# Bf16 copies of the FFN weights with padded rows in DRAM, and a new order of steps in two stages

## What was changed

Both bf16 tensors get 32 spare elements at the end of each row of 2048 or 1024, so that neighbouring rows no longer touch in memory. The amount of data is the same. The step times of both stages are replaced by others; the number of steps and what each one does stay. The two places where the `w_ffn_in` block is copied, and the load of the FFN, get the flattened form of the same access.

```diff
-    w_ffn_in_h = nc.dram_tensor("w_ffn_in_h", [22, 128, 8, 2, 128], BF16, kind="Internal").ap()
-    w_ffn_out_h = nc.dram_tensor("w_ffn_out_h", [22, 128, D], BF16, kind="Internal").ap()
+    w_ffn_in_h = nc.dram_tensor("w_ffn_in_h", [22, 128, 2048 + 32], BF16, kind="Internal").ap()[:, :, 0:2048]
+    w_ffn_out_h = nc.dram_tensor("w_ffn_out_h", [22, 128, D + 32], BF16, kind="Internal").ap()[:, :, 0:D]
...
-                e.dma(w_ffn_in_h[k], w_ffn_in[k]).then_inc(*c_in.up(k))
+                e.dma(w_ffn_in_h[k], w_ffn_in[k].rearrange("p k u c -> p (k u c)")).then_inc(*c_in.up(k))
...
-                    e.dma(wfi[nb % 3][:, :, :, :], w_ffn_in_h[j]).then_inc(*f_wfi[nb % 3].up(nb))
+                    e.dma(wfi[nb % 3][:, :, :, :].rearrange("p k u c -> p (k u c)"), w_ffn_in_h[j]).then_inc(*f_wfi[nb % 3].up(nb))
```

and of the tables, among others:

```diff
-    "A8": (-24.6, -23.4, -15.5, -14.7, -11.5, -11.4, -10.6, -10.2, -8.9, -8.4),
+    "A8": (-34.4, -28.4, -20.9, -20.1, -18.0, -16.9, -16.0, -15.8, -14.7, -11.0),
-    "K": (-6.0, -0.9, 6.5, 8.9, 10.4),
-    "K_at": -25.6,
+    "K": (-3.2, 1.9, 7.6, 10.0, 11.5),
+    "K_at": -27.2,
-    "G": (-63.0, -57.6, -50.2),
+    "G": (-63.0, -59.2, -51.5),
-    "sample_E": -8.6,
+    "sample_E": -5.2,
-    "N_at": -117.3,
-    "N_pitch": 10.4,
+    "N_at": -113.1,
+    "N_pitch": 12.9,
-    "pe": {'L': {2: 1.2}, 'R': {0: 0.8, 1: 0.6}, 'G': {1: 1.8}},
+    "pe": {'L': {2: 1.2}, 'R': {0: 0.8, 1: 0.6}, 'G': {1: 1.8}, 'B': {1: 4.0}},
```

More of the change, by code:

```diff
@@ L265 @@
     "period": 28.0,
-    "A": (0.0, 2.3, 5.8, 9.9, 12.5, 13.9, 17.4, 19.9, 23.2, 24.4),
-    "B": (0.1, 3.1, 8.3, 8.7, 11.6, 13.6),
-    "M": (0.1, 3.4, 4.7, 7.1, 9.2, 11.7),
+    "A": (0.0, 2.7, 5.8, 9.9, 12.5, 13.9, 17.4, 19.9, 23.2, 24.4),
+    "B": (0.1, 3.1, 8.3, 8.7, 11.6, 13.5),
+    "M": (0.1, 3.4, 4.7, 7.1, 9.2, 12.2),
     "M_at": 4.6,
     "M_pitch": 14.6,
-    "A8": (-24.6, -23.4, -15.5, -14.7, -11.5, -11.4, -10.6, -10.2, -8.9, -8.4),
+    "A8": (-34.4, -28.4, -20.9, -20.1, -18.0, -16.9, -16.0, -15.8, -14.7, -11.0),
     "A8_at": -31.4,
-    "K": (-6.0, -0.9, 6.5, 8.9, 10.4),
-    "K_at": -25.6,
[L275 to L279, removed]
+    "K": (-3.2, 1.9, 7.6, 10.0, 11.5),
+    "K_at": -27.2,
+    "a": (1.0, 16.0),
+    "a_at": -8.9,
+    "q": (-4.7,),
+    "q_at": -4.0,
+    "G": (0.0, 3.9),
     "G_at": 2.2,
@@ L282 @@
     "H": (0.1, 3.6),
-    "H_at": 68.0,
+    "H_at": 67.5,
     "H_pitch": 6.6,
@@ L287 @@
     "k_pitch": 5.5,
-    "v": (0.9,),
+    "v": (0.4,),
     "v_at": 187.1,
     "v_pitch": 3.9,
-    "g": (-3.7,),
+    "g": (-3.6,),
     "g_at": 2.5,
-    "ge": (-12.1, 7.0, 9.1, 13.8),
+    "ge": (-16.9, -1.1, 1.0, 5.7),
     "ge_at": 53.2,
     "h": (-0.2,),
-    "h_at": 67.0,
-    "he": (6.1, 9.3, 10.0, 11.8),
+    "h_at": 66.9,
+    "he": (3.7, 6.9, 7.6, 14.0),
     "he_at": 116.7,
-    "m": (-3.8, 2.8, 4.3, 5.2),
-    "m_at": 174.1,
-    "ve": (-0.9,),
+    "m": (-3.8, 3.9, 4.2, 5.2),
+    "m_at": 174.3,
+    "ve": (-1.2,),
     "ve_at": 223.6,
-    "x": (7.7, 9.5),
-    "x_at": 230.2,
+    "x": (8.9, 10.7),
+    "x_at": 231.9,
     "x_pitch": 2.4,
-    "w": (5.1,),
+    "w": (5.4,),
     "w_at": 220.0,
@@ L310 @@
     "pe": {},
-    "act": {'B': {1: 1.9, 2: 1.4, 4: 0.1, 0: 0.6, 5: 0.3}, 'M': {4: 0.5}, 'G': {0: 0.2}},
+    "act": {'B': {1: 1.9, 2: 1.4, 4: 0.1, 0: 0.6, 5: 0.3}, 'M': {4: 0.5}, 'G': {0: 0.2}, 'H': {0: 0.8}},
     "dve": {'A': {3: 0.9}},
@@ L316 @@
     "period": 66.0,
-    "L": (0.0, 5.9, 11.8, 15.8, 19.9, 31.2, 32.5, 36.9, 42.5, 47.2, 54.9, 57.2, 67.1),
-    "R": (67.5, 72.1, 79.8, 92.1, 98.6, 117.3, 123.1, 130.9),
-    "G": (-63.0, -57.6, -50.2),
[L320 to L327, removed]
+    "L": (0.0, 5.9, 11.8, 15.8, 19.9, 31.2, 32.5, 36.9, 42.5, 47.7, 54.9, 57.2, 67.1),
+    "R": (67.5, 73.4, 79.8, 92.1, 98.6, 117.3, 123.1, 130.9),
+    "G": (-63.0, -59.2, -51.5),
+    "A": (-73.3, -66.4, -64.4, -62.1, -55.7, -50.8, -50.7, -50.0, -46.5, -36.1, -31.3, -27.0, -23.3),
+    "P": (-20.2, -15.8, -11.2, 0.2),
+    "B": (-91.4, -81.2),
+    "E": (-80.0, -74.4),
+    "W": (495.1, 509.0),
+    "sample_L": 4.6,
+    "sample_R": -1.4,
+    "sample_G": 0.3,
     "sample_A": -0.2,
-    "sample_P": 0.2,
+    "sample_P": 0.4,
     "sample_B": -0.2,
-    "sample_E": -8.6,
-    "N": (-5.5, -0.5, 2.9, 6.2, 7.9),
-    "N_at": -117.3,
-    "N_pitch": 10.4,
+    "sample_E": -5.2,
+    "N": (-5.5, -0.5, 2.2, 6.2, 8.2),
+    "N_at": -113.1,
+    "N_pitch": 12.9,
     "N2_at": -65.2,
     "N2_pitch": 9.1,
-    "C": (-118.0, -102.2, -76.8, -41.0),
+    "C": (-118.0, -98.3, -76.8, -41.0),
 }
 GLAGS = {
[2 rows of a table removed]
[2 rows of a table added]
     "dve": {'P': {2: 3.1, 3: 0.1, 0: 0.6}, 'A': {2: 2.6, 8: 0.4}, 'L': {12: 0.8}, 'R': {5: 0.8, 2: 1.0, 3: 2.7, 4: 0.2}, 'G': {2: 0.1}, 'B': {0: 1.9}},
[1 row of a table removed]
[1 row of a table added]
 }
@@ L2751, in pool_out @@
         for j in range(3):
-            e.dma(wfi[j][:, :, :, :], w_ffn_in_h[j]).then_inc(*f_wfi[j].up(j))
+            e.dma(wfi[j][:, :, :, :].rearrange("p k u c -> p (k u c)"), w_ffn_in_h[j]).then_inc(*f_wfi[j].up(j))
         for ti in range(17):
```

## The computation

```python
xn = rmsnorm(x, g_pre_mix)
... = split(xn @ w_in)                 # projections of all branches, and merge gates
o_hg  = hgrn2_chunked(...)             # gated linear recurrence
o_gdn = gdn_chunked(...)               # gated delta rule, after a causal convolution
o_mem = softmax(mq @ mem_k.T) @ mem_v  # cross-attention
merged = g_hg*(o_hg @ w_br_hg) + g_gdn*(o_gdn @ w_br_gdn) + g_mem*(o_mem @ w_br_mem)
h = x + rmsnorm(merged @ w_out, g_post_mix)
gate, up = split(rmsnorm(h, g_pre_ffn) @ w_ffn_in)    # w_ffn_in: 1024 x 5632, float32
y = h + rmsnorm((silu(gate)*up) @ w_ffn_out, g_post_ffn)   # w_ffn_out: 2816 x 1024, float32
```

## Where the time went without the edit

| | |
|---|---|
| median time (three executions) | 1620.97 us (1613.07 to 1823.41) |
| profiled execution, its own time | 1620.79 us |
| its span, slowest core | 1619.3 us (all cores 1597.9 to 1619.3) |
| TensorE (PE) busy | 1433.4 us, 89% |
| VectorE, ScalarE, GpSimd busy | 782.3, 715.6, 553.2 us |
| DMA packets of the core | 44887, 159.22 MB |
| share of PE in the chain of waits | 70%; "issue" 4%, DMA 3% |
| casts of `w_ffn_in` | 22 of 512 KB written, 15.8 us median from issue to landing |
| casts of `w_ffn_out` | 22 of 256 KB written, 16.9 us median |

### Profiler output for the unedited kernel

How to read it: one execution, slowest core, us unless ns; L and a number is a source line. 1 busy time by engine, 2 the same in 40 slices (tenths; PEclk the granted TensorE clock), 3 DMA queues, 4 the chain that set the end, 5 groups by cost and what they waited for, 6 DMA issues and landing times.

```text
span 1619.3 us, 29793 instructions; the slowest of 8 cores (1597.9 to 1619.3 us)
## 1 busy us (share of the span) xinstructions
PE 1433.4 (89%) x12438; PEld 877.6 (54%) x12438; DVE 782.3 (48%) x1248; ACT 715.6 (44%) x1360; POOL 553.2 (34%) x582
## 2 busy tenths in 40 slices
PE   3678887887759888898799999999999999999996
PEld 2457776766637676776444444444444444444542
DVE  3676656666426878665522222258432422423420
ACT  1885656656634686787622222256212112112221
POOL 4434545545344333211133333367222112111102
PEclk9799989989779998998899999999999999999998
DMA  8426554642675444334541121033752432423411
GB/s 182 110 86 86 73 73 73 93 79 46 122 143 160 129 110 126 66 53 79 105 107 31 27 40 21 7 122 120 242 186 78 156 107 106 151 92 117 131 53 46
DMA packets 44887, 159.22 MB, mean 98 GB/s; under 512 B 6444, under 2 KB 7696, under 8 KB 43664
## 3 DMA queue, kind: packets, MB, share of 16 engines
q0 software_dynamic: 31296, 110.49, 32.1%
q1 hardware_dynamic: 13456, 46.82, 8.5%
HBM read 191.34 MB, written 36.36 MB: 141 GB/s over the span
## 4 chain that ended last, share of the span: by engine, by line
PE 70%; ACT 10%; DVE 10%; issue 4%; DMA 3%; POOL 2%; POOLq 0%; DVEq 0%; ACTq 0%
PE psum L106 68%; ACT L116 3%; PE psum L111 2%; ACT glnv L116 1%; ACT mP L116 1%; DVE hth L158 1%; DMA wkv<-w_mem_kv 1%; DVE xs L127 1%; DVE hS L121 1%; DMA decay_h<-gGT 1%; ACT hln L116 1%; DVE gVb L121 1%; DVE gqnT L133 1%; DVE xnT L121 0%; DVE gknT L121 0%
## 5 line engine op out<-in xcount | busy, mean ns | idle before, releaser
L106 PE MATMUL psum<-hnT,wfi 128*128 128x512 bf16 (+1 forms) x1760 | 315.3, 342 | 1.3 <-DMA wfi<-w_ffn_in_h 1.3
L106 PEld LDWEIGHTS psum<-hnT,wfi 128*128 128x128 bf16 x1760 | 147.9, 98 | 166.9 <-DMA wfi<-w_ffn_in_h 1.9
L106 PE MATMUL psum<-xnT,wgate 128*128 128x512 bf16 (+1 forms) x960 | 192.9, 346 | 2.8 <-DVE hln L121 2.1
L116 ACT ACTIVATE fth<-psum 128x512 f32<-128x512 f32 x110 | 57.5, 523 | 233.0 <-PE psum L106 228.7
L116 ACT ACTIVATE mgth<-psum 128x512 f32<-128x512 f32 (+1 forms) x117 | 60.1, 521 | 182.7 <-DVE mgterm L133 107.2
L106 PEld LDWEIGHTS psum<-xnT,wgate 128*128 128x128 bf16 x960 | 83.2, 99 | 96.0 <-issue 5.1
L133 DVE SCALAR_TENSOR_TENSOR fs<-fth,psum 128x512 f32<-128x512 f32 x110 | 65.4, 594 | 142.0 <-ACT fth L116 141.1
L106 PE MATMUL psum<-wfoa,actT 128*128 128x512 bf16 (+1 forms) x578 | 130.3, 379 | 0.0
L101 POOL DMA_DIRECT2D wfi<-w_ffn_in_h x88 | 47.2, 536 | 232.1 <-PE psum L106 228.1
L116 ACT ACT_TABLE_LOAD x75 | 96.2, 1283 | 23.0 <-DVE mgterm L133 10.4
L106 PE MATMUL psum<-xnT,whg 128*128 128x256 bf16 (+1 forms) x864 | 99.9, 275 | 0.2 <-DVE mKcT L138 0.2
(11 more groups left out here) (336 smaller groups left out, 2776.8 us busy)
## 6 DMA issues: line engine op xcount, KB each, us to landing
wfi<-w_ffn_in_h POOLq DMA_DIRECT2D x88, 512.0 KB, 4.2
w_ffn_in_h<-w_ffn_in POOLq DMA_DIRECT2D x22, 512.0 KB, 15.8
xt<-x_prompt SPq DMA_DIRECT2D x16, 512.0 KB, 4.1
oxt<-x_prompt SPq DMA_DIRECT2D x16, 512.0 KB, 3.4
y_prompt<-fyt SPq DMA_DIRECT2D x16, 512.0 KB, 2.7
wgate<-w_in_gates POOLq DMA_DIRECT2D x8, 768.0 KB, 7.0
w_ffn_out_h<-w_ffn_out POOLq DMA_DIRECT2D x22, 256.0 KB, 16.9
wfoa<-w_ffn_out_h POOLq DMA_DIRECT2D x17, 256.0 KB, 5.0
```

What stands on the lines that cost most here:

```text
L106: return self.go(self.h.matmul(out, lhsT=lhsT, rhs=rhs, start=start, stop=stop))
L116: return self.go(self.h.activation(out=out, in_=in_, func=func, **kw))
```

## Measured

Run time went down by 1.1%.

| | before | after |
|---|---|---|
| median time, all executions | 1618.79 us | 1600.63 us |
| ratio after / before | | 0.9889, 95% interval 0.9866 to 0.9913 |
| slowest core of the profiled execution | 1619.3 us | 1597.9 us |

The kernel became 1.1% faster, 18 us by the medians.

A forecast was written before the change was run, and what follows sets the result against it. The prediction took the first stage's long round of small steps, with engines waiting on one another, as what can move. 12 us from shorter waits and decay trip plus 4 us from the new order made 16 us: 1604 us, range 1578 to 1628.

The forecast's parts named there:

- The FFN does not move: From 850 us on, TensorE nearly always busy and FFN loads the same bytes into the same buffers: nothing there should move.
- The casts in large pieces make TensorE's instructions arrive late: First stage, beside the casts: TensorE's six unexplained waits, 20.9 us in all, are instructions held up at the DMA engines.
- Three quarters of 20.9 us, less what is given back: First stage: smaller pieces remove three quarters of TensorE's waits; with the trip's 4 us about 20 us, 12 us after give-back.
- the term of 12 us: First stage: net gain counted from shorter TensorE waits and a shorter decay trip, after part is given back.
- the discount of 8 us: First stage: part of about 20 us given back, as VectorE, ScalarE and the round's next wait take over, leaving 12 us.
- The decay trip through DRAM gets 4 us shorter: First stage: one decay round trip on the chain, 2.99 + 7.13 us, returns to about 6 us undisturbed, saving 4 us.
- the strongest way to the other side: First stage: many small cast pieces fill the queues, decay trips of six windows lose 5 us more each, time 1645 us.
- The new order fits the streams to the shorter stalls, 4 us: The new order of steps mostly fits the streams to the shorter stalls; given 4 us, without a row showing it.
- The weights' load of 17 us stays: After the first stage: the 17 us wait for the attention weights stays.

## Looking back

### Why the prediction was right in its total, and wrong in three terms of it

The kernel became 1.1% faster, ratio 0.9889 (0.9866 to 0.9913); forecast were 1604 us and 16 us less, measured 1600.6 and 18 less. **The main cause is the padding behind each row, which makes the casts write in small pieces.** With padded rows alone, the order of steps untouched, the kernel took 1607.6 us, ratio 0.9932: 11 of the 18 us. The casts (the copies of the FFN weights to bf16, from DRAM to DRAM) then go out in 4 KB and 2 KB pieces instead of 32 KB and 16 KB ones, and the time in which TensorE waits for nothing visible, while the casts run, falls from 12.7 to 2.8 us a core. How much of the 11 us is the size of the pieces alone is shown only in part: pieces of 4 KB and 2 KB without any padding, in a dense tensor, gave ratio 0.9965, about 6 us, and 7.6 of the 11.2 us by which padded rows bring the second stage forward. The other 7 us of the change go with the new order of the second stage; of these the traces place 4.7 us in the stretch of the merge gates, 265.2 us before and 260.5 after.

*The FFN does not move.* Right: the stretch of its first-layer matmuls was 431.5 us before and 431.7 after (medians of the cores).

*The casts in large pieces make TensorE's instructions arrive late.* Right as a mechanism. The stalls fell in four kernels whose steps were in the same order: 12.7 us a core with pieces of 32 KB, 5.8 with 16 KB, 5.2 with 4 KB rows at a stride of 8 KB, 2.8 with padded 4 KB rows. That it is instructions that come late can be read from the kernel before. The DMA engines serve a queue of instructions beside the casts, with this row for 139 to 396 us on the slowest core:

```profile
q8 instruction: 25, 0.41, 0.7%
```

These are blocks of 16 KB. On its eight cores TensorE had 35 stalls of over 1 us in that stretch, and in each of them a block had just landed when TensorE went on, 0.9 to 1.5 us earlier. The 31 such stalls with the new order alone and the 9 with padded rows alone are the same, 0.7 to 1.6 us. With 27 blocks in 257 us a random moment has one that close in one case of ten, as an estimate from these numbers. That the block waits behind the large pieces is not seen directly. What speaks for it is that a 32 KB piece took 4.4 us in the median, and a 16 KB piece 2.2 us where the casts were cut to that, and that the longest stall of a core fell from 4.0 to 2.1 us in the mean between the same two kernels. The Trainium skill, "Runtime: NRT & Kernel Launch", section Instruction fetch mechanics, says that each engine's instructions are fetched in blocks of 16 KiB and that the sequencer drives its own DMA queue for them. The size of these packets agrees. It also calls the cost of a block mostly hidden; here that did not hold beside the large casts, with 7 to 21 us of stalls on a core. The same skill, "DMA: Bandwidth & Descriptors", section Queues, rings and completion order, says that a DMA engine goes round its queues and drains a whole packet, typically some 9 to 17 descriptors, from one before it turns to the next. If one piece here is one descriptor, the eight 4 KB pieces that fall to each of 16 engines would still go in one turn by that rule, and cutting would bring nothing; measured, the stalls fell from 12.7 to 2.8 us, and the measurement decides.

*Three quarters of 20.9 us, less what is given back.* The size was off twice, and the errors cancelled; that the term of 12 us met the 11 of padded rows alone is luck. 20.9 us was the slowest core of one execution; the mean of the cores was 12.7, of which padded rows took 9.9. And the discount of 8 us, for what VectorE and ScalarE would take back, did not show: with padded rows the median core opened the second stage 11.2 us earlier, more than the stalls that went. Over the cores of the kernel before, each us of stall went with 1.24 us more at the end of the stage (correlation 0.96). Part of that may be TensorE's granted clock, 0.84 in the window with the two longest stalls and 0.97 in the same window after; no run separates it.

*The decay trip through DRAM gets 4 us shorter.* Wrong, this is the step that failed: the trip gets a little longer. The prediction took one long trip of the chain for the work of the casts, a write of 3.0 us and a read of 7.1. That read is one of 48 in the stretch, over all cores, and no other took over 6.4 us. With padded rows alone the write took 2.9 us to land in the mean instead of 2.1, and the read 4.1 instead of 4.3, so a trip lost half a us. GpSimd waited 3.0 us for each write where it had waited 2.1. The writes share GpSimd's queue with the casts, and they are slow when casts are still under way: with two casts in flight 2.2 us before and 3.5 with padded rows. In the kernel in which each cast also sent 832 packets of 4 or 8 bytes, the wait was 9.9 us each, and the stage ended 30 us later although TensorE's own stalls were gone. So the strongest way to the other side was a real one, but with 4 KB pieces it cost 0.5 to 1 us a trip where it was priced at 5.

*The new order fits the streams to the shorter stalls, 4 us.* Wrong in place, small in size. With padded rows and only the first stage's new order the kernel took 1607.7 us, the same as with the padding alone. The new order of the second stage gives the rest, with or without the padding: 670 to 672 us from the start of that stage to the FFN, where it was 676 to 678. The trace shows it at the entry to the merge gates. A chain of a state update, a table load and a normalization took 5.9 us there, with TensorE idle for 2.1 of them, and now runs beside matmuls. Which entry of the tables does it was not tried.

*The weights' load of 17 us stays.* Right: 17.7 us.

Two sums of the prediction are not exact: 16 us off 1621 is 1605, not 1604, and six trips at 5 us would lead to 1651 us, not 1645. Neither changes anything here.

What stays open is where the difference between dense and padded 4 KB rows comes from, about 4 us at the end of the first stage: from the addresses, or from casts that land later.

### What to carry to other kernels

A bulk copy in the background that nobody waits for can still cost, by the size of its pieces. Here a contiguous DRAM-to-DRAM copy went out in 16 large pieces, and beside them the blocks of instructions came late. Look for "issue" waits of a busy engine in the stretch of such a copy, on every core and not only on the slowest, and try cutting the pieces to some KB by making the rows not adjacent. Then look at the small transfers that the critical round depends on, for they can pay for it: the decay writes rose from 2.1 to 2.9 us here. And look at the packet sizes of any rearranged access, not only at their count.

### What the runs showed of the hardware

- Copies of 512 KB and 256 KB from one contiguous range of DRAM to another went out in 16 packets each; a gap of 64 bytes after each row turned them into 128, with no loss in FFN load time (3.7 to 4.2 us to land).
- Every one of the 35 TensorE stalls of over 1 us beside the large casts ended 0.9 to 1.5 us after a 16 KB block of instructions had landed.
- The stalls differ from core to core by a factor of three in one execution (7.2 to 20.9 us) of the same program. The time of a kernel is its slowest core's, so removing them also removed much of the spread: the first stage ended within 8.4 us on all cores with padded rows alone and within 2.9 us with the whole change, where it was 19 us.
- Adding a third dimension, with an outer size of 2, to the same 4 KB rows left the data in 4 KB packets but added 832 packets of 4 or 8 bytes to each transfer, and one load of 512 KB took 13.9 us instead of 4.2.
